# Three dilated-attention groups of a hybrid decoder layer: stage by stage, or in one block with the next group's projection spread over the attention turns

**Trace summary.** One profiled execution on the slowest core, in us unless ns is written; L12 is line 12 of the kernel. 1 busy time (PEld: TensorE's weight loads), 2 busy tenths in 40 slices (PEclk: granted clock), 3 DMA queues, 4 the chain that ended last, 5 costly groups with the idle time before them and its releaser, 6 DMA issues. The chain is left out here.

```text
span 3109.8 us, 63150 instructions
## 1 busy us (share of the span) xinstructions
PE 2763.6 (89%) x27386; PEld 2282.9 (73%) x27386; DVE 1177.9 (38%) x2663; ACT 1003.0 (32%) x2011; POOL 416.5 (13%) x366
## 2 busy tenths in 40 slices
PE   6779595789999999999986999986999999999695
PEld 3667474556666666666665888886999999999584
DVE  2110201437777777777775100023322222222423
ACT  2110201145555555555544101012333222333312
POOL 0000000011112111111110111010222122221010
PEclk9879596889999999999996999998999999999898
DMA  3211203210101001001001011020111111111011
GB/s 144 85 65 40 97 15 117 78 42 11 35 3 35 27 11 35 13 24 34 3 14 51 23 44 44 23 104 28 48 48 40 47 47 47 43 44 47 31 42 64
DMA packets 58930, 139.42 MB, mean 45 GB/s; under 512 B 5168, under 2 KB 37168, under 8 KB 53584
## 3 DMA queue, kind: packets, MB, share of 16 engines
q1 hardware_dynamic: 54672, 117.22, 11.0%
q10 hardware_dynamic: 4032, 18.88, 1.8%
HBM read 119.54 MB, written 16.54 MB: 44 GB/s over the span
## 5 line engine op out<-in xcount | busy, mean ns | idle before, releaser
L1564 PE MATMUL psum<-hT,rkv_w 128*64 128x256 f32 (+1 forms) x3072 | 412.8, 395 | 10.1 <-DMA rkv_w<-in_w_pair 8.8
L1564 PEld LDWEIGHTS psum<-hT,rkv_w 128*64 128x64 f32 x3072 | 213.0, 138 | 114.8 <-issue 30.5
L163 PE MATMUL psum<-ff_high,ff_w_high 128*128 128x352 f32 x768 | 247.7, 323 | 0.0
L163 PE MATMUL psum<-ff_low,ff_w_high 128*128 128x352 f32 x768 | 246.3, 321 | 0.0
L163 PE MATMUL psum<-ff_high,ff_w_low 128*128 128x352 f32 x768 | 246.1, 320 | 0.0
L1886 POOL TENSOR_TENSOR ff_w_low<-ff_raw,ff_w_high 128x1024 fp32r<-128x1024 f32 x64 | 153.7, 2401 | 615.2 <-ACT ff_w_high L1881 615.2
L2307 DVE TENSOR_TENSOR rwkv_out<-rwkv_out,psum 128x352 f32<-128x352 f32 x192 | 100.1, 521 | 254.6 <-PE psum L163 254.6
L163 PE MATMUL psum<-h_high,ff_w_high 128*128 128x352 f32 x576 | 185.8, 323 | 0.4 <-POOL ff_w_low L1886 0.4
L163 PE MATMUL psum<-h_high,ff_w_low 128*128 128x352 f32 x576 | 184.7, 321 | 0.0
L163 PE MATMUL psum<-h_low,ff_w_high 128*128 128x352 f32 x576 | 184.7, 321 | 0.0
L2303 DVE TENSOR_TENSOR ff_low<-ff_up,ff_high 128x352 fp32r<-128x352 f32 x96 | 57.7, 601 | 314.5 <-ACT ff_high L2287 314.5
(11 more groups left out here) (346 smaller groups left out, 5872.2 us busy)
## 6 DMA issues: line engine op xcount, KB each, us to landing
ff_raw<-in_w_ff SPq DMA_DIRECT2D x64, 512.0 KB, 3.5
rkv_w<-in_w_pair SPq DMA_DIRECT2D x24, 512.0 KB, 4.1
merge_w<-in_w_mix SPq DMA_DIRECT2D x8, 1152.0 KB, 6.3
rwkv_out<-in_kc ACTq DMA_DIRECT2D x4, 2048.0 KB, 13.3
ple_w<-in_w_ple SPq DMA_DIRECT2D x8, 640.0 KB, 3.9
rwkv_out<-in_xT SPq DMA_DIRECT2D x2, 2112.0 KB, 10.9
rwkv_out<-in_xT SPq DMA_DIRECT2D x1, 4224.0 KB, 14.7
out_yT<-y SPq DMA_DIRECT2D x8, 528.0 KB, 3.1
```

The costliest lines, as they stand in the source:

```text
L163: last = nc.tensor.matmul(acc[:, n, 0:TT], a[:, k, :], b[:, k, at], start=k == 0 and b is x_hi and a is w_hi, stop=k == kt - 1 and a is w_lo)
L1564: mm = nc.tensor.matmul(ahead[half[a], 0:width(v)], w3[:, k, n * P + a * C:n * P + a * C + C], hT[:, k, cols(v)], start=k == 0, stop=k == ...
```

**Old kernel.**

- median of 3 runs: 3109.93 us (3106.81 to 3111.95)
- the profiled execution's own time: 3111.63 us
- its span, first to last instruction: 3109.8 us
- mean granted TensorE clock: 0.934 of full speed
- PE busy: 2763.6 us, 89% of the span
- DVE, ACT, POOL busy: 1177.9, 1003.0, 416.5 us
- the attention blocks: 31.8 to 568.4 us of the span
- `attention_ends`: 568.4 to 620.8 us

**Computes.**

```python
h = rmsnorm(x, norm_mix);  z = h @ w_in                      # q, k, v columns of three groups
for gi in range(3):
    o, l = dilated_attn_prompt(q[gi], k[gi], v[gi], d, n_back)   # 128-query blocks: own keys and the block before
    # s = q.k * scale + mask;  m = max(s);  e = exp(s - m);  den = sum(e);  o = (e / den) @ v;  l = m + log(den)
    # the sampled tokens: the same against their cache and the new keys (dilated_attn_sample)
alpha = softmax(stack(l), over groups)
attn = sum_g alpha_g * o_g                                   # then projected, gated, merged
```

**Modification.** One block, `attention_groups`, takes the place of the three times three blocks. q, k and v get a second set of tiles (`qkv[g % 2]`). Group 0's projection stays as it was, ahead of the turns. The projections of groups 1 and 2 are cut into 12 query/key pieces (8 matmuls of 352 tokens into bank 7, `QA`) and 9 value pieces (8 matmuls into the second half of bank 6, `VA`; the first half is the output `O`). They are issued inside the turns of the group before: `QK_TURNS` and `V_TURNS` say how many in each, two in the first turns, one later, none in the last. A piece waits for the eviction of the piece before it; ACT evicts the query/key pieces, DVE the value pieces; a value piece and `O` are kept apart by waits, since they share a bank. The `stage` row gets four slots. ACT copies the transposes before the next exponentials, not among them. The loads of the next weights go from ACT's queue to SP's; the cached keys stay on ACT's, behind the first turn's copy. The cached values of group 1 are no longer loaded early: they are loaded in `attention_ends`, behind `cg_rows`, and the wait ahead of the samples' value products is for all of them (48 in place of 32).

```diff
+QK_TURNS = (2, 2, 2, 2, 2, 1, 1, 0)
+V_TURNS = (2, 2, 1, 1, 1, 1, 1, 0)
+ROWS = 4
...
+            def _(sp):
...
+                sp.wait_ge(full[0], 3)
+                sp.dma_start(wa[:, :], ins["w_qk"][1]).then_inc(wa_in, 16)
+                for g in range(GROUPS):
...
+                    if g < GROUPS - 1:
+                        sp.wait_ge(v_full[g], NB + 1)
+                        sp.dma_start(wb[:, :], ins["w_kv"][g + 1]).then_inc(wb_in, 16)
...
+                    for t in range(NB):
+                        out_s.wait(sp, "o", at(g, t))
+                        act_s.wait(sp, "e3", at(g, t))
...
+                        sp.dma_start(dst, stage[:, t % ROWS, :]).then_inc(stored[t % ROWS], 16)
+                        if g == 0 and qk_at(t) < 3 * NT <= qk_at(t + 1):
+                            sp.wait_ge(full[1], 3 * NT)
+                            sp.dma_start(wa[:, :], ins["w_qk"][2]).then_inc(wa_in, 16)
...
+            def _(pe):
...
+                def query_piece(g, m):
+                    i, n = divmod(m, NT)
+                    if m:
+                        pe.wait_ge(evac[g], m)
...
+                    for k in range(KT):
+                        last = nc.tensor.matmul(QA, weights(i)[:, k, :], hT[:, k, cols(n)], start=k == 0, stop=k == KT - 1)
+                    last.then_inc(full[g], 1)
+                def value_piece(g, b):
+                    if b:
+                        pe.wait_ge(v_evac[g], b)
...
+                    value_block(g, b, VA)
...
+                for g in range(GROUPS):
...
+                    for t in range(2):
+                        scoring(g, t)
+                    for t in range(NB):
+                        turned(g, t)
+                        spare = more and t < NB - 1
+                        if spare:
+                            query_piece(g + 1, qk_at(t))
+                        if spare:
+                            out_s.wait(pe, "o", at(g, t) - 1)
+                            value_piece(g + 1, v_at(t))
+                        if t + 2 < NB:
+                            scoring(g, t + 2)
+                        if spare:
+                            for m in range(qk_at(t) + 1, qk_at(t + 1)):
+                                query_piece(g + 1, m)
+                            pe.wait_ge(v_evac[g + 1], v_at(t) + 1)
+                        values(g, t)
+                        if spare:
+                            for b in range(v_at(t) + 1, v_at(t + 1)):
+                                out_s.wait(pe, "o", at(g, t))
+                                value_piece(g + 1, b)
+                    sample_scores(g)
...
+            def _(act):
...
+                for g in range(GROUPS):
+                    more = g < GROUPS - 1
+                    weights(g, 0)
+                    for t in range(NB):
+                        copied(g, t)
+                        if t == 0:
+                            cached_keys(g)
+                        if more and t < NB - 1:
+                            evacuate(g + 1, qk_at(t))
+                        if t + 1 < NB:
+                            weights(g, t + 1)
+                        if more:
+                            for m in range(qk_at(t) + 1, qk_at(t + 1)):
+                                evacuate(g + 1, m)
...
+            def _(vec):
...
+                    for t in range(NB):
+                        if more and t < NB - 1:
+                            values_kept(g + 1, v_at(t))
+                        if t + 2 < NB:
+                            maxima(g, t + 2)
+                        if t == 4:
+                            sample_queries(g)
+                        output(g, t)
+                        if more:
+                            for b in range(v_at(t) + 1, v_at(t + 1)):
+                                values_kept(g + 1, b)
...
-            pe.wait_ge(v_in, 32)
+            pe.wait_ge(v_in, 48)
...
-                               [(lora_w, ins["w_lora"], lora_in), (v_late[2][0], ins["vc2"][:, v_late[2][1], :, :], v2_in), (shift0[:, :, :], ins["shift0"], shift_in), (outs["v_new"], vnew[:, :, :], v_stored)],
+                               [(lora_w, ins["w_lora"], lora_in), (v_mid, ins["vc1"][:, 0:6, :, :], v_in), (v_rest[:, :, :, :], ins["vc1"][:, 6:DB, :, :], v_in), (v_late[1][0], ins["vc2"][:, v_late[1][1], :, :], v2_in), (v_late[2][0], ins["vc2"][:, v_late[2][1], :, :], v2_in), (shift0[:, :, :], ins["shift0"], shift_in), (outs["v_new"], vnew[:, :, :], v_stored)],
```

More of the change, by code:

```diff
@@ L311, in _, with value_block @@
                 wv = wb[:, KT * P:].rearrange("p (k c) -> p k c", k=KT)
[L312 to L325, removed]
+                weights = lambda i: wk[:, :, i * P:(i + 1) * P] if i < 3 else wk1
+                def value_block(g, b, acc):
                     for k in range(KT):
@@ L329, in _ @@
                         else:
[L330 to L359, removed]
@@ L362, in attention_prompt @@
[L362 to L388, removed]
+                            rows, toks = BL, dilated(hT[:, k, 0:SEQ], g, (b, b // 2, b)[g], BL, b % 2)
@@ new lines, in value_block, with first_projection @@
+                        last = nc.tensor.matmul(acc[0:rows, :], toks, wv[:, k, :], start=k == 0, stop=k == KT - 1)
+                    last.then_inc(v_full[g], 1)
+                def first_projection():
+                    pe.wait_ge(arrive[1], 32)
+                    norm.tensor(pe)
+                    pe.wait_ge(wa_in, 16)
+                    for i in range(4):
+                        if i >= 2:
+                            pe.wait_ge(evac[0], i - 1)
+                        if i == 3:
+                            pe.wait_ge(wb_in, 16)
+                        product(nc, psum[:, 3 * (i % 2):3 * (i % 2) + 3, :], weights(i), hT, KT, (lambda k: norm.ready(pe, k)) if i == 0 else (lambda k: None)).then_inc(full[0], 1)
+                    for b in range(NB + 1):
+                        if b >= 2:
+                            pe.wait_ge(v_evac[0], b - 1)
+                        value_block(0, b, psum[:, 6 + b % 2, 0:AW])
@@ L400, in scores, with scoring @@
-                def scores(t):
-                    act_s.wait(pe, "e3", t - 2)
+                        lo = t * BL - (BL if both(g, t) else 0)
+                        return kT[rows, b, lo:lo + keyed(g, t)]
+                    return kT[rows, b, 0:SEQ].rearrange("p (i r) -> p r i", r=STEP[g])[:, first(g, t), 0:keyed(g, t)]
+                def scoring(g, t):
+                    act_s.wait(pe, "e3", at(g, t) - 2)
                     for b in range(2):
@@ L442, in maxima @@
+                for b in range(NB + 1):
+                    values_kept(0, b)
+                vec_s.begin(vec)
+                out_s.begin(vec)
+                def maxima(g, t):
+                    s, r, nk = t % 2, t % ROWS, keyed(g, t)
                     m = att("pairs") if g == 2 else att("band")[:, 2 * BL - nk:]
-                    score_s.wait(vec, "scores", t)
+                    score_s.wait(vec, "scores", at(g, t))
                     vec_s.done("mask", nc.vector.tensor_tensor(S[s][:, :, 0:nk], S[s][:, :, 0:nk], m[:, None, :].to_broadcast([P, HPG, nk]), ALU.add))
-                    vec_s.wait(vec, "mask", t)
@@ L487, in _ @@
-            @block.sync
-            def _(sp):
-                rows = scratch.rearrange("(i r) c -> r i c", r=STEP[g])
-                for t in range(NB):
-                    out_s.wait(sp, "o", t)
-                    act_s.wait(sp, "e3", t)
-                    if g == 0:
-                        dst = scratch[t * BL:(t + 1) * BL, g * STG:(g + 1) * STG]
-                    else:
-                        lo = BL if g == 1 and both(t) else 0
-                        dst = rows[first(t), lo:lo + BL, g * STG:(g + 1) * STG]
-                    sp.dma_start(dst, stage[:, t % 2, :]).then_inc(stored[t % 2], 16)
-                for s in range(2):
-                    sp.wait_ge(stored[s], 16 * (NB // 2) * (g + 1))
```

300 lines of the change are left out of this document (180 added, 120 removed).

**Effect.** The kernel now needs 3.8% less time.

The changed kernel takes 2990.9 us (median of 4 runs, 2988.3 to 2994.8), the kernel before in the same comparison 3108.4 (3104.4 to 3112.0): a ratio of 0.9623, 95% interval 0.9607 to 0.9640. The forecast was 2998 us. The profiled run took 2994.8 us with a span of 2992.9, 116.9 us shorter than the span before; the mean granted clock rose from 0.934 to 0.957.

The account below looks back on a forecast made before the run. It took TensorE to bound the projections and a circle of waits at low clock the attention. Attention ending 130.5 us sooner, less a 17.2 us wait for cached values, gave 3111.6 - 113.3 = 2998 us, range 2975 to 3042.

Parts of the forecast that it names:

- Group 0: Group 0's attention with group 1's projection inside: 91.1 us projection, 30.9 attention, 5.2 samples, plus stops and clock loss; 135.3 us.
- group 1: Group 1's attention with group 2's projection inside: 91.6 us projection, 24.7 attention, 6.3 samples, plus stops and clock loss; 130.7 us.
- group 2: Last group's attention, with no projection pieces to lay in: head, turns at half clock, samples and block end; 48.7 us.
- the wait for cached values: In `attention_ends`, PE waits ahead of the samples' value products for 4 MB queued behind the rows; 17.2 us.
- the lower clock charged at its head: At a group's head, idle PE was taken to drop to half clock for 5.3 us, losing 2.6 us once a group.
- The stops: PE waits left unhidden per group: 3.0 us at the head, 1.2 at second value pieces, 1.3 in the last turn.
- the product of busy time and mean clock: Estimate of attention's own PE work at full clock: 30.9 us for group 0, 24.7 us for group 1.
- The change lays the second over the first: The next groups' projections, 183 us, run inside some 215 us of attention where PE is idle or at half speed.
- rival D: A wait chains pieces to the turn, so they add up as before; about 3095 us or no change; chance 0.02.
- covered edits: In the attention turns, four `stage` slots remove a 7.3 us store wait; moved weight loads arrive in time.
- Rival A: Each of 42 pieces in the turns shows its eviction handshake, about 1.0 us: 42 us, so 3040 us; chance 0.15.
- Rival B: Interleaved turns stay at 1.2 GHz, so 250 us of work takes as long again: some 3240 us; chance 0.04.

**Why the prediction was right, and where it was not.**

*The terms.* Group 0 135.3 predicted, 130.7 measured; group 1 130.7 and 133.1; group 2 48.7 and 48.4; the wait for cached values 17.2 and 16.2. Their sum is off by 3.5 us of 117, in part by luck: groups 0 and 1 miss by 4.6 and 2.4 us in opposite directions.

*Group 0* was too long: the lower clock charged at its head (2.6 us) didn't come, the first piece begins at 1.00. The stops are those forecast: 2.3 us at the head, 1.1 in the last turn, 0.5 at each of two value pieces. *Group 1* was too short: PE is busy for 129.2 us where I summed 122.6. Its first piece took 6.48 us in place of 5.00, at a granted clock of 0.74 over 258.0 to 264.5. So a ramp came in one group of two and cost 1.5 us, not 2.6. The larger part is the product of busy time and mean clock, called an estimate there: it takes all of PE's work to be twice as fast at full clock, and group 1's scores aren't. They take 13.6 us in the kernel before, at 0.55, and 13.6 in the changed one, at 0.97, where the product allowed 7.5; group 0's fall from 13.5 to 8.4 (single ones in the last section).

*Group 2* hit term by term: head 4.4 us (4.3), turn 0 10.2 (9.6), a turn 4.0 (3.9), at the half clock that I had taken.

*The wait for the cached values* was 16.2 us by the order of the queue, and moving the load in two steps took it to 8.4 and 1.1.

*What was wrong is the reason.* The prediction says "The change lays the second over the first", and its rival D gives 3095 us or no change if the pieces add up as before. That state is the version with all pieces behind the last turn, and it takes 3013; with the old turn as well it takes 3079. The step that failed is the one on covered edits: the four slots were given the 7.3 us of group 0 and the two new orders in the turn nothing, and the runs give 28 and 38 without pieces. The total came out because the sum charged PE's work at full clock plus the stops that remain, and that is the end state whichever edit leads to it. How much each part brings needs the terms of the states between, and those I hadn't worked out.

*Rival A* did not show: PE's stops ahead of pieces are 2.1 us in all. It isn't far, though: with the second query/key piece moved behind the first, its stops and what came with them cost 19 us. *Rival B* did not show either: clock 0.99 and 0.97 with short stops in every group. The Trainium skill, page TensorE: Matmul & The Clock Gate, section on a second failure mode by PSUM-queue cycling, has small idle times between matmul groups bringing the clock down; in the changed kernel the few stops of 0.5 us between pieces in two alternating banks did not. In the back-to-back version what followed a stop of 1.00 us ran at 0.70 (the window of that 5.64 us piece).

**What to carry to other kernels.**

When a change both fills an engine's idle time and shortens what it waits for, the two are partly the same microseconds: work out each alone and both together before saying which one pays. Filler covers a wait only if it stands in the queue between the producer and the consumer of that wait, so count it by place, not by amount; and look where the filler's own eviction stands, for it can become that producer. Busy time multiplied by the mean clock is not the work at full clock: compare one instruction's duration at both levels first. A load taken off a busy queue has to be given a new place with a due time; here that alone was worth 16 us, and moved too late it held a block open.

**What the runs showed of the hardware.**

Group 2's turns run at half clock without a gap in PE's busy time. Three turns of the changed kernel, then three turns with 256 keys in the version with all pieces behind the last turn:

```profile
405.20:417.20 12.00, 12.00 (x62) 10.33 (x62) 5.63 (x10) 5.98 (x27) 0.00 (x0) 0.50 0.33 99
```

```profile
135.00:147.20 12.20, 12.05 (x99) 10.22 (x99) 8.48 (x10) 8.55 (x27) 0.00 (x0) 1.00 0.11 38
```

Busy 12.00 of 12.00 us at 0.50, and 12.05 of 12.20 at 1.00, so the profile's busy share doesn't tell the granted clock here. The 6.2 us stop in group 2's turn 0 isn't the cause: with the keys split it is gone, and the clock is 0.50 from 392 us on as well. The stop of 2.1 us at the group's head remains there. The Trainium skill, page TensorE: Matmul & The Clock Gate, section What's actually happening, says that the gate follows how busy the array has been; this trace doesn't agree as far as the profile's busy time goes. What tells the two apart stays open.

Two 2 MB DMAs issued back to back hold ACT's queue for 7.66 us here; issued three turns apart they take 0.61 us each.

Not every matmul follows the clock. Group 1's scores read every fourth token. These are one turn's, eight matmuls of 256 keys, in the kernel before and in the changed one, at granted clocks of 0.50 and 1.00 over the two stretches:

```profile
327.69 2.19 PE L405 MATMUL psum<-kT,qT 64*128 64x256 f32 x8
289.74 2.19 PE L455 MATMUL psum<-qkv 64*128 64x256 f32 x8
```

And the same in group 0, which reads adjacent tokens, again at 0.50 and 1.00:

```profile
151.03 2.08 PE L405 MATMUL psum<-kT,qT 64*128 64x256 f32 x8
156.49 1.13 PE L455 MATMUL psum<-qkv 64*128 64x256 f32 x8
```

That the spacing of the tokens is the reason was not tested by itself.
